# Long convolutions: the filter's last transform step split over two turns

## The chip, the cores and the metric

The kernel runs on all 8 cores of one Trainium2 chip. Every core runs the same program on its own inputs, with no exchange between cores. The time is that of the slowest core, in microseconds of device time.

## The reference

One layer of a hybrid backbone on 2048 latent and 128 context tokens of width 1024. The part that matters here is the Hyena group: two long convolutions one after the other over 512 channels, each with a filter as long as the sequence, computed through Fourier transforms.

```python
def fft_long_conv(u, k_f, bias):
    L = u.shape[1]
    U = jnp.fft.rfft(u, n=2 * L, axis=1)
    y = jnp.fft.irfft(U * k_f[None], n=2 * L, axis=1)[:, :L]
    return y + u * bias.astype(jnp.float32)

v, x1, x2 = jnp.split(hy, 3, axis=-1)
k_f = hyena_filter_fft(x.shape[1], ...)      # rfft of a filter made by a small MLP
z = x1 * fft_long_conv(v, k_f[:, 0], p['hy_bias'][0])
z = x2 * fft_long_conv(z, k_f[:, 1], p['hy_bias'][1])
```

Ahead of it stand the modulation, a norm, the input projection and a gated recurrence; behind it the output projection and a gated feed-forward network. All of it is float32.

## The kernel before

Three stages follow one another: `in_proj`, `hyena` and `tail`. The change is in `hyena`.

**Turns.** The 512 channels are four tiles of 128 (`ct`), and each tile goes through two convolutions (`order` 0 and 1), so there are eight turns, `turn = 2 * ct + order`, 0 to 7. The transform of length 4096 is made of two steps of length 64 as matmuls against tables, with an exchange between partitions through DRAM in the middle.

**The convolution's steps in a turn**, each cut into batches of one PSUM bank (512 columns):
- `turn_rows` 0 to 3: transposes of `v` (order 0) or of `z`, the result of the turn before (order 1); ScalarE copies them to `rows`.
- `first` 0 to 7: first transform step; ScalarE copies each into one of four slots of `hy_sent` and then issues the store to DRAM from its own queue (`first_send`). SyncE issues the read back, rearranged, into `hy_spectrum` (`first_fetch`, two batches behind).
- `second` 0 to 7: second step. It waits for all eight fetches. Its result is multiplied with the filter's spectrum (`f_re`, `f_im`, kept in `home`) by ScalarE, GpSimd and VectorE.
- `back1`, `turn_pairs`, `back2`: the inverse; `back2` ends with the bias on VectorE and the gating product on GpSimd, which writes `z`.

**The filter's steps**, made in turn t for turn t + 1: `taps` 0 to 7 (matmul, decay by VectorE), `f_first` 0 to 7 (copied and stored by ScalarE, `f_first_send`, and fetched by SyncE, `f_first_fetch`, into `f_spectrum`), and `f_second` 0 to 7, the filter's last transform step: 4 matmuls of 128 columns per batch; ScalarE copies the real half twice into `f_re` (two copies of 64x512), VectorE the imaginary half twice into `f_im`. Small work for the 128 context tokens (`ctx_...`) and late columns of the modulation (`ada`) is strewn in between.

**Order.** It is written out by hand as lists of (step, batch), and every engine walks the same list (`each_turn`): SyncE issues what concerns it, TensorE, ScalarE, GpSimd and VectorE likewise. An engine's queue is in order, so a waiting instruction holds what stands behind it. `BOTH` is the list of turns 1 to 6, `FIRST_TURN` that of turn 0, `ONLY_CONV` that of turn 7, which has no filter to make. `interleave` spreads several lists evenly over one another; `moved` puts the sends and fetches behind `first` and `f_first`. In a turn, `bulk_middle` is the place where SyncE loads the gates (and stores `z` in even turns), `bulk_last` that of the loads for the next tile.

**PSUM.** The convolution's batches go round four banks (`conv_bank`), the filter's round three (`filter_bank`). A batch waits until the batch four (or three) places ahead in its chain has been evicted.

In the order before, a middle turn starts with `turn_rows` and `first`, with `taps` 0 and 1 among them. Then come `bulk_middle`, `f_first` 0 to 5 mixed with `taps` 2 to 7, `second` with `f_first` 6 and 7, `back1`, and last `turn_pairs` and `back2` mixed with `f_second` 0 to 5; `f_second` 6, `ctx_filter` and `f_second` 7 close the turn.

## Time and profile before

| what | value |
|---|---|
| three timed runs | 1464.04, 1469.89, 1586.78 us (median 1469.89) |
| profiled execution | 1462.81 us |
| span of its slowest core (core 1) | 1461.0 us |
| spans of the eight cores | 1427.2 to 1461.0 us |
| busy in the span | TensorE 88%, its weight loads 74%, VectorE 60%, ScalarE 49%, GpSimd 28% |
| turns 0 to 7 of the `hyena` stage | about 578 to 1130 us of the span |

The span goes from the first to the last instruction of a core. Times inside it are microseconds from its start, durations of single instructions are those of the profiled execution. A TensorE that is busy all the time is not yet at its peak. In the rows below, PE is TensorE, DVE is VectorE, ACT is ScalarE, POOL is GpSimd and SP is SyncE; a "q" behind a name is that engine's queue issuing a DMA. A row of the windows view has the stretch and its length, then busy microseconds (and instructions) of TensorE, of its weight loads, of VectorE, ScalarE and GpSimd, then the granted TensorE clock as a share of full speed, the mean busy share of the 16 DMA engines, and what they moved in GB/s. A row of the timeline view has start and duration, and in brackets the idle time of the engine ahead of it with what ended it.

### The profile page before, as it was taken

The page shows a single profiled execution, that of the slowest core. Times are in us where ns is not written, and L with a number is a line of the kernel's source. Part 1 is how long each engine was busy: PE and PEld are TensorE (multiplying, and loading weights), DVE is VectorE, ACT ScalarE, POOL GpSimd, SP SyncE. Part 2 cuts the span into 40 slices and gives each one's busy share as a digit, 9 for nine tenths or more (in the row PEclk, how much of TensorE's full clock was granted, in tenths as well). Part 3 has the DMA queues.
Part 4 walks back from the last instruction along what each step waited for, and adds up shares of the span by engine and source line. Part 5 has one row for each costly group of instructions (what it writes and reads, how often), then busy time and mean ns, then how long its engine had stood idle before and what let it go on. Part 6 is the DMA issues. An engine that isn't in the chain of part 4 may idle for free. (4 is left out here: it accounts for less than half of the span.)

```text
span 1461.0 us, 20854 instructions; the slowest of 8 cores (1427.2 to 1461.0 us)
## 1 busy us (share of the span) xinstructions
PE 1278.9 (88%) x7908; PEld 1076.0 (74%) x7908; DVE 880.8 (60%) x1411; ACT 717.0 (49%) x1266; POOL 411.0 (28%) x376
## 2 busy tenths in 40 slices
PE   5588999999999957799989998998968967999987
PEld 1376777887786745687777877786848857999986
DVE  5677567675876753444435544453523866999843
ACT  4563452352443715466556656574644435555531
POOL 4354322423333200212021203130303466233211
PEclk9589999999999988999999999999888989999998
DMA  8630111111211099839393758556561422444451
GB/s 261 179 134 30 53 62 35 60 55 35 65 49 41 31 269 246 258 112 251 111 279 114 227 149 241 153 172 180 145 184 39 155 83 72 146 145 145 149 187 42
DMA packets 125459, 195.23 MB, mean 134 GB/s; under 512 B 16622, under 2 KB 87662, under 8 KB 121710
## 3 DMA queue, kind: packets, MB, share of 16 engines
q1 hardware_dynamic: 102608, 144.60, 34.1%
q10 hardware_dynamic: 22752, 49.29, 9.9%
q8 instruction: 64, 1.05, 0.3%
q14 instruction: 35, 0.29, 0.1%
HBM read 146.69 MB, written 46.96 MB: 133 GB/s over the span
## 5 line engine op out<-in xcount | busy, mean ns | idle before, releaser
L1538 POOL TENSOR_TENSOR early<-early,home 128x512 f32<-128x512 f32 x64 | 86.3, 1350 | 355.2 <-ACT early L1486 355.2
L1794 PE MATMUL tail_banks<-tail_in_hi,tail_w_split 128*128 128x272 f32 (+1 forms) x656 | 148.8, 317 | 0.8 <-POOL tail_w_split L1962 0.8
L976 PE MATMUL in_banks<-xh_rest,in_w_hi 128*128 128x512 f32 (+2 forms) x384 | 137.9, 359 | 0.0
L976 PE MATMUL in_banks<-xl_rest,in_w_hi 128*128 128x512 f32 (+2 forms) x384 | 135.2, 352 | 0.0
L976 PE MATMUL in_banks<-xh_rest,in_w_lo 128*128 128x512 f32 (+2 forms) x384 | 135.2, 352 | 0.0
L1588 DVE TENSOR_TENSOR hy_by_channel<-filter_bank,early 128x512 f32<-128x512 f32 x64 | 44.2, 691 | 130.1 <-PE filter_bank L1371 129.9
L443 ACT ACTIVATE padded<-in_banks 128x384 f32<-128x384 f32 (+1 forms) x80 | 33.9, 466 | 170.3 <-PE in_banks L976 76.1
L1794 PEld LDWEIGHTS tail_banks<-tail_in_hi,tail_w_split 128*128 128x128 f32 x656 | 112.6, 189 | 1.1 <-issue 1.0
L1794 PE MATMUL tail_banks<-tail_in_lo,tail_w_split 128*128 128x272 f32 (+1 forms) x328 | 103.9, 317 | 0.0
L1338 PE MATMUL conv_bank<-hy_spectrum,early 128*128 128x128 f32 x512 | 76.5, 302 | 26.8 <-DMA hy_spectrum<-swap_first_dram 23.8
L1338 PEld LDWEIGHTS conv_bank<-hy_spectrum,early 128*128 128x128 f32 x512 | 71.0, 214 | 37.3 <-issue 33.3
L1371 PEld LDWEIGHTS filter_bank<-early 128*128 128x128 f32 x512 | 66.6, 198 | 41.0 <-issue 29.1
L2059 DVE SCALAR_TENSOR_TENSOR ffn_hidden<-grid,tail_early,ffn_hidden 128x256 f32<-128x256 f32 x176 | 87.3, 496 | 7.7 <-ACT grid L1924 2.2
L1595 DVE COPY home<-filter_bank 64x512 f32<-64x512 f32 x64 | 44.4, 695 | 74.0 <-ACT home L1498 53.0
L1371 PE MATMUL filter_bank<-early 128*128 128x128 f32 x512 | 71.1, 284 | 19.9 <-PEq L330 13.8
L976 PE MATMUL in_banks<-xh_first,in_w_hi 128*128 128x512 f32 x160 | 69.8, 436 | 10.5 <-POOL in_w_lo L140 7.4
L976 PEld LDWEIGHTS in_banks<-xl_rest,in_w_hi 128*128 128x128 f32 x384 | 72.3, 188 | 8.8
L976 PEld LDWEIGHTS in_banks<-xh_rest,in_w_hi 128*128 128x128 f32 x384 | 72.2, 188 | 8.7
L976 PEld LDWEIGHTS in_banks<-xh_rest,in_w_lo 128*128 128x128 f32 x384 | 72.2, 188 | 8.7
L1383 PE MATMUL filter_bank<-f_spectrum,early 128*128 128x128 f32 x512 | 71.3, 285 | 6.8 <-issue 6.6
L1476 ACT ACTIVATE f_sent<-filter_bank 128x512 f32<-128x512 f32 x64 | 38.2, 597 | 70.4 <-PE filter_bank L1375 64.9
L138 POOL TENSOR_TENSOR in_w_hi<-in_w_whole,zero 128x1024 fp32r<-128x1024 f32 x20 | 41.5, 2074 | 111.0 <-PE in_banks L976 75.8
(251 smaller groups left out, 3305.0 us busy)
## 6 DMA issues: line engine op xcount, KB each, us to landing
swap_f_first_dram<-f_sent ACTq DMA_DIRECT2D x64, 256.0 KB, 6.6
f_spectrum<-swap_f_first_dram SPq DMA_DIRECT2D x64, 256.0 KB, 6.4
swap_first_dram<-hy_sent ACTq DMA_DIRECT2D x64, 256.0 KB, 4.3
hy_spectrum<-swap_first_dram SPq DMA_DIRECT2D x64, 256.0 KB, 5.9
tail_early<-w_up_in SPq DMA_DIRECT2D x29, 512.0 KB, 4.4
in_w_whole<-w_in_in SPq DMA_DIRECT2D x20, 512.0 KB, 4.1
home<-x_rows_in SPq DMA_DIRECT2D x17, 512.0 KB, 8.0
pre_dram<-in_result SPq DMA_DIRECT2D x8, 1088.0 KB, 5.1
```

The source lines that it names most:

```text
L138: nc.gpsimd.tensor_tensor(wb["hi"][:, u], wb["whole"][:], wb["zero"], ALU.add).then_inc(wb["hi_ready"], 1)
L443: last = nc.scalar.activation(padded[:, to:to + width], bank[:, first:first + width], ACT.Copy)
L976: last = pe.matmul(by_tile(out, b), weight[:, u, k], in_block(first, rest, b, k), start=(k == 0 and j == 0), stop=(k == KM - 1 and j == 2))
L1338: last = pe.matmul(four(bank)[:, q], second_t[:, g], spectrum[:, g], start=True, stop=True)
L1371: last = pe.matmul(four(bank)[:, q], hidden[:, rt * P:rt * P + P], w3[:, f_order(order, turn)], start=True, stop=True)
L1383: last = pe.matmul(four(bank)[:, q], second_t[:, 4 * j + q], f_spectrum[:, 4 * j + q], start=True, stop=True)
L1476: nc.scalar.activation(f_sent[:, j % 4].rearrange("p q c -> p (q c)"), filtered, ACT.Copy).then_inc(out[stage], 1)
L1538: nc.gpsimd.tensor_tensor(swapped[:, j % 2], swapped[:, j % 2], f_im[:, 4 * j:4 * j + 4], ALU.mult).then_inc(cross_ready, 1)
L1588: nc.vector.tensor_tensor(flat4(taps[:, j % 2]), filtered, flat4(decay[:, 4 * j:4 * j + 4]), ALU.mult).then_inc(out[stage], 1)
L1595: nc.vector.tensor_copy(to[64:128], filtered[64:128])
L1794: last = pe.matmul(out, weight[:, slot, i], value(k), start=(first and i == 0 and j == 0), stop=(final and i == tiles - 1 and j == 2))
L2059: last = nc.vector.scalar_tensor_tensor(out=lat, in0=grid[:, f % 2, dy:dy + OWN_LAT // GRID_W, dx:dx + GRID_W], scalar=tap_weight(f, dy, d ...
```

## The change

The eight batches of `f_second` for the next turn no longer all run at the end of a turn.
- `f_second` 0 to 3 stay at the end of turn t, mixed with `turn_pairs` and `back2`. `ctx_filter` closes the turn.
- `f_second` 4 to 7 run in turn t + 1, mixed with `turn_rows` 2 and 3 and `first`, ahead of `bulk_middle` (also in turn 7).
- `taps` 0 and 1, which stood among `turn_rows` and `first`, now stand behind `bulk_middle` in every turn; there all of `taps` and `f_first` 0 to 5 are mixed.

The new start of turns 1 to 7 is: `turn_rows` 0, 1, `first` 0, `f_second` 4, `first` 1, `turn_rows` 2, `first` 2, `f_second` 5, `first` 3, `turn_rows` 3, `f_second` 6, `first` 4, 5, 6, `f_second` 7, `first` 7, each `first` with its send and fetches as before. The end of a turn is: `turn_pairs` 0, 1, `f_second` 0, `ada` 3, `turn_pairs` 2, 3, `back2` 0, `f_second` 1, `turn_pairs` 4, `ada_turn` 3, `turn_pairs` 5, `back2` 1, `f_second` 2, `turn_pairs` 6, 7, `ctx_back`, `back2` 2, `f_second` 3, `back2` 3, `ctx_filter`.

The filter's chain of PSUM banks is no longer a list fixed per turn but the order in which the whole program walks the filter's batches (`filter_order`). SyncE's fetches into `f_spectrum` now also wait until TensorE has read all of it (`mm["f_second"]`). No operation is added or dropped.

```diff
--- before.py
+++ after.py
@@ -1091,7 +1091,6 @@
              + numbered("turn_pairs", 6, 7) + numbered("back2", 2, 3))
 FILTER_FIRST, FILTER_SECOND = one_ahead("taps", "f_first"), numbered("f_second", *range(8))
 CONV_CHAIN = CONV_FIRST + CONV_MIDDLE + CONV_LAST
-FILTER_CHAIN = FILTER_FIRST + FILTER_SECOND
 BATCHES = {"turn_rows": 4, "first": 8, "second": 8, "back1": 8, "turn_pairs": 8, "back2": 4, "taps": 8, "f_first": 8, "f_second": 8,
            "ctx_turn": 1, "ctx_forward": 1, "ctx_back": 1, "ctx_taps": 1, "ctx_filter": 1,
            "ada": LATE_PER_TURN, "ada_turn": LATE_PER_TURN}
@@ -1103,24 +1102,18 @@
 
 
 MOVED = ("first", "f_first")
-TAPS_IN_FIRST, IN_GAP = 2, 14
+SECOND_AHEAD, IN_GAP = 4, 14
 CTX_FORWARD = [("ctx_turn", 0), ("ctx_taps", 0), ("ctx_forward", 0)]
 SEND_FIRST = moved(CONV_FIRST, *MOVED)
-SEND_FIRST_AND_TAPS = moved(CONV_FIRST[:2] + FILTER_FIRST[:1] + CONV_FIRST[2:5] + FILTER_FIRST[1:2]
-                            + CONV_FIRST[5:], *MOVED)
+SEND_FIRST_AND_SECOND = moved(CONV_FIRST[:2] + interleave(CONV_FIRST[2:], FILTER_SECOND[SECOND_AHEAD:]), *MOVED)
 FILTER_ONCE = moved(interleave(FILTER_FIRST, [("ctx_taps", 0)]), *MOVED)
 WITH_FILTER = (CONV_MIDDLE[:2] + FILTER_FIRST[IN_GAP:IN_GAP + 1] + CONV_MIDDLE[2:3] + FILTER_FIRST[IN_GAP + 1:]
                + CONV_MIDDLE[3:4] + interleave(CONV_MIDDLE[4:], ada(1) + ada(2)))
-LAST_HALF = ([("bulk_last", 0)] + interleave(CONV_LAST, FILTER_SECOND[:6], ada(3) + [("ctx_back", 0)])
-             + interleave(FILTER_SECOND[6:], [("ctx_filter", 0)]))
-
-
-def from_taps(n):
-    return moved([("bulk_middle", 0)] + interleave(FILTER_FIRST[n:IN_GAP], CTX_FORWARD + ada(0)) + WITH_FILTER + LAST_HALF, *MOVED)
-
-
-FIRST_TURN, BOTH = from_taps(0), SEND_FIRST_AND_TAPS + from_taps(TAPS_IN_FIRST)
-ONLY_CONV = moved(CONV_FIRST + [("bulk_middle", 0), ("ctx_turn", 0), ("ctx_forward", 0)] + ada(0) + ada(1) + CONV_MIDDLE[:8]
+LAST_HALF = ([("bulk_last", 0)] + interleave(CONV_LAST, FILTER_SECOND[:SECOND_AHEAD], ada(3) + [("ctx_back", 0)])
+             + [("ctx_filter", 0)])
+FIRST_TURN = moved([("bulk_middle", 0)] + interleave(FILTER_FIRST[:IN_GAP], CTX_FORWARD + ada(0)) + WITH_FILTER + LAST_HALF, *MOVED)
+BOTH = SEND_FIRST_AND_SECOND + FIRST_TURN
+ONLY_CONV = SEND_FIRST_AND_SECOND + moved([("bulk_middle", 0), ("ctx_turn", 0), ("ctx_forward", 0)] + ada(0) + ada(1) + CONV_MIDDLE[:8]
                   + interleave(CONV_MIDDLE[8:] + CONV_LAST[:4], ada(2) + ada(3) + [("ctx_back", 0)]) + CONV_LAST[4:], *MOVED)
 
 
@@ -1205,7 +1198,11 @@
             for turn in range(2 * CT):
                 ct, order = divmod(turn, 2)
                 for stage, j in (FIRST_TURN if turn == 0 else BOTH if turn < 2 * CT - 1 else ONLY_CONV):
-                    batch(stage, j, ct, order, turn, turn + 1)
+                    batch(stage, j, ct, order, turn, turn if stage == "f_second" and j >= SECOND_AHEAD else turn + 1)
+
+        filter_order = []
+        each_turn(None, lambda stage, j, ct, order, turn, f_turn:
+                  filter_order.append((stage, j, f_turn)) if stage in ("taps", "f_first", "f_second") else None)
 
         def sends_before(stage, j, turn, f_turn):
 
@@ -1260,6 +1257,8 @@
                             sp.wait_ge(keep["result_stored"], stored_before(N_IN))
                             sp.wait_ge(keep["mixed_stored"], 32 * CT)
                             sp.wait_ge(keep["states_stored"], 16)
+                        if f_turn:
+                            sp.wait_ge(mm["f_second"], f_turn * 8)
                         sp.wait_ge(f_sent_done[j % 4], sends_before("f_first", j, turn, f_turn) * 16 + 16)
                         sp.dma_start(f_spectrum[SLOT_ROWS[j]:P:8],
                                      across(d["swap_f_first"][j])).then_inc(f_spectrum_loaded, 16)
@@ -1301,18 +1300,14 @@
                             pe.wait_ge(biased if before == "back2" else out[before], turn * BATCHES[before] + jb + 1)
                         elif turn:
                             pe.wait_ge(biased, turn * 4 - 3 + at)
-                    elif (stage, j) in FILTER_CHAIN:
-                        at = FILTER_CHAIN.index((stage, j))
+                    elif (stage, j, f_turn) in filter_order:
+                        at = filter_order.index((stage, j, f_turn))
                         bank = filter_bank[:, at % 3]
-                        before, jb = FILTER_CHAIN[at - 3 if at >= 3 else 21 + at]
                         if at >= 3:
-                            pe.wait_ge(out[before], f_turn * 8 + (jb + 1))
+                            before, jb, fb = filter_order[at - 3]
+                            pe.wait_ge(out[before], fb * 8 + jb + 1)
                             if before == "f_second":
-                                pe.wait_ge(re_ready, f_turn * 9 + (jb + 2))
-                        elif turn is not None:
-                            pe.wait_ge(out[before], f_turn * 8 + (jb - 7))
-                            if before == "f_second":
-                                pe.wait_ge(re_ready, f_turn * 9 + (jb - 7))
+                                pe.wait_ge(re_ready, fb * 9 + jb + 2)
                     four = lambda t: t.rearrange("p (q c) -> p q c", q=4)
                     if stage == "turn_rows":
 
@@ -1448,7 +1443,7 @@
                 def batch(stage, j, ct, order, turn, f_turn):
                     at = CONV_CHAIN.index((stage, j)) if (stage, j) in CONV_CHAIN else 0
                     bank = conv_bank[:, at % 4, :]
-                    filtered = filter_bank[:, FILTER_CHAIN.index((stage, j)) % 3] if (stage, j) in FILTER_CHAIN else None
+                    filtered = filter_bank[:, filter_order.index((stage, j, f_turn)) % 3] if (stage, j, f_turn) in filter_order else None
                     if stage == "first_send":
                         act.wait_ge(out["first"], turn * 8 + j + 1)
                         nc.scalar.dma_start(d["swap_first"][j], sent[:, j % 4]).then_inc(sent_done[j % 4], 16)
@@ -1556,7 +1551,7 @@
                 def batch(stage, j, ct, order, turn, f_turn):
                     at = CONV_CHAIN.index((stage, j)) if (stage, j) in CONV_CHAIN else 0
                     bank = conv_bank[:, at % 4, :]
-                    filtered = filter_bank[:, FILTER_CHAIN.index((stage, j)) % 3] if (stage, j) in FILTER_CHAIN else None
+                    filtered = filter_bank[:, filter_order.index((stage, j, f_turn)) % 3] if (stage, j, f_turn) in filter_order else None
                     bias = params[:, bass.ds(ct + (hb0 + order * CT), 1)]
                     flat4 = lambda t: t.rearrange("p q c -> p (q c)")
                     if stage == "second":
```

## Rows read from the trace of the kernel before

**Rows 1.** The page: busy time, share of the span and instructions of TensorE.
```profile
PE 1278.9 (88%) x7908; PEld 1076.0 (74%) x7908; DVE 880.8 (60%) x1411; ACT 717.0 (49%) x1266; POOL 411.0 (28%) x376
```

**Rows 2.** Windows by turn: us, busy by engine (count), clock, DMA share, GB/s.
```profile
643.44:710.45 67.01, 63.04 (x495) 52.55 (x494) 32.93 (x59) 42.19 (x81) 12.02 (x12) 1.00 0.63 177
710.45:783.88 73.43, 64.65 (x496) 54.28 (x495) 33.69 (x59) 42.18 (x81) 15.90 (x12) 0.95 0.67 194
...
923.34:993.15 69.81, 64.67 (x496) 54.18 (x495) 32.93 (x59) 42.66 (x82) 12.02 (x12) 0.98 0.57 170
...
1066.39:1130.20 63.81, 47.99 (x339) 41.15 (x337) 15.66 (x33) 28.75 (x55) 13.40 (x11) 0.80 0.42 127
```

**Rows 3.** TensorE's waits in turns 1 to 7: total us, times, longest.
```profile
PE conv_bank L1338 <- DMA hy_spectrum<-swap_first_dram: 23.8, 6, 6.4
```

**Rows 4.** TensorE's timeline (start, us, idle before): second step, turns 1, 2, 5, 7.
```profile
669.21 2.02 PE L1338 MATMUL conv_bank<-hy_spectrum,early 128*128 128x128 f32 x16
...
742.06 3.75 PE L1338 MATMUL conv_bank<-hy_spectrum,early 128*128 128x128 f32 x16 [5.59 <-DMA hy_spectrum<-swap_first_dram]
...
950.28 2.02 PE L1338 MATMUL conv_bank<-hy_spectrum,early 128*128 128x128 f32 x16 [1.42 <-DMA hy_spectrum<-swap_first_dram]
...
1092.49 6.58 PE L1338 MATMUL conv_bank<-hy_spectrum,early 128*128 128x128 f32 x32 [5.29 <-DMA hy_spectrum<-swap_first_dram]
```

**Rows 5.** Windows of turns 1, 2 and 7, cut at the last send.
```profile
657.69:669.21 11.52, 10.27 (x76) 7.69 (x75) 4.81 (x14) 4.03 (x8) 0.00 (x0) 1.00 1.01 289
710.45:725.09 14.64, 13.62 (x63) 8.14 (x61) 3.46 (x5) 8.88 (x18) 0.00 (x0) 1.00 0.53 160
725.09:742.06 16.97, 10.12 (x75) 7.69 (x75) 5.38 (x13) 4.03 (x8) 0.00 (x0) 0.94 0.97 280
...
1079.50:1092.49 12.99, 4.04 (x40) 2.86 (x41) 1.91 (x8) 0.83 (x3) 0.00 (x0) 0.57 1.03 255
```

**Rows 6.** SyncE's queue in turn 2, and DMA issues of turns 1 to 7.
```profile
733.34 1.00 SPq L1226 DMA_DIRECT2D early<-pre_dram  x1
...
early<-pre_dram SPq DMA_DIRECT2D x6, 1088.0 KB, 11.5
```

**Rows 7.** Timeline of TensorE around the start of turn 2.
```profile
709.56 1.06 PE L1383 MATMUL filter_bank<-f_spectrum,early 128*128 128x128 f32 x8
...
713.18 1.95 PE L1330 MATMUL conv_bank<-early 128*128 128x512 f32 x4 [0.77 <-issue]
...
726.17 1.16 PE L1371 MATMUL filter_bank<-early 128*128 128x128 f32 x8 [1.32 <-ACT f_sent L1476]
```

**Rows 8.** Timeline of TensorE and GpSimd, `back2` 2, end of turn 0.
```profile
636.30 1.90 PE L1361 MATMUL conv_bank<-back_table,hy_spectrum 128*128 128x64 f32 x16
638.03 1.11 PE L1383 MATMUL filter_bank<-f_spectrum,early 128*128 128x128 f32 x8
...
639.06 1.28 POOL L1548 TENSOR_TENSOR hy_z<-early 128x512 f32<-128x512 f32 x1 [2.72 <-DVE early L1576]
```

**Rows 9.** Timeline of ScalarE from the end of turn 1 into turn 2.
```profile
711.07 0.31 ACT L1515 ACTIVATE home<-home 1x128 f32<-1x128 f32 x1
...
711.87 0.59 ACT L1495 ACTIVATE home<-filter_bank 64x512 f32<-64x512 f32 x1
712.48 1.08 ACT L1463 ACTIVATE early<-conv_bank 128x512 f32<-128x512 f32 x2
714.31 0.60 ACT L1470 ACTIVATE hy_sent<-conv_bank 128x512 f32<-128x512 f32 x1 [0.74 <-PE conv_bank L1330]
...
715.37 0.60 ACT L1470 ACTIVATE hy_sent<-conv_bank 128x512 f32<-128x512 f32 x1 [0.47 <-PE conv_bank L1330]
...
724.46 0.60 ACT L1470 ACTIVATE hy_sent<-conv_bank 128x512 f32<-128x512 f32 x1 [1.84 <-DMA swap_first_dram<-hy_sent]
```

**Rows 10.** Span of core 7, and its TensorE's wait for the same fetch.
```profile
core 7: 1456.4 us, clock 0.943
...
PE conv_bank L1338 <- DMA hy_spectrum<-swap_first_dram: 13.7, 5, 6.6
```

## The prediction

> **What bounds the kernel now.** I first read the page and the spans of the cores. TensorE is busy for most of the span [rows 1], and the slowest core decides the time, so everything below is read on core 1. The change only touches the long-convolution stage. That stage has eight turns, and cutting it at the first row transpose of each turn gives the table of [rows 2]. Turn 1 takes 67.0 us and stands for the odd turns 1 and 3, turn 2 takes 73.4 and stands for the even turns 2, 4 and 6, and the last turn takes 63.8. TensorE is busy for about 63 to 65 us of a full turn whichever it is, so an odd turn is bound by TensorE's own work. An even turn has some 6 us more, and the list of waits [rows 3] says what they are: 23.8 us in which the second step waits for the fetch of `hy_spectrum`.
>
> The starts of the second step place those 23.8 us [rows 4]. In turn 1 it starts at 669.21 with no wait. In turn 2 it starts at 742.06 after 5.59 us of waiting, in turn 5 after 1.42 and in turn 7 after 5.29. The 11.5 us that are left of the 23.8 lie nearly all in turns 4 and 6, which repeat turn 2. Measured from the turn's start, the second step begins at 25.8 us in turn 1, 31.6 in turn 2, 26.9 in turn 5 (950.28 against a start of 923.34, [rows 2]) and 26.1 in turn 7.
>
> That wait ends a chain with two parts, and [rows 5] cuts turns 1, 2 and 7 at their boundary, the issue of the last send. The first part goes from the turn's start to that issue: 14.64 us in turn 2, 14.25 in turn 1 (643.44 to 657.69), 13.11 in turn 7 (1066.39 to 1079.50). It is paced by ScalarE, which evicts every `first` and issues its send. The second part is the exchange through memory: 16.97, 11.52 and 12.99 us, in which the DMA engines are 97 to 103% busy. Turn 2's exchange is the longest, and it is also the one beside which the queue of SyncE starts a 1088 KB load of gates [rows 6]; in odd turns the code loads only the core's own window there, 402 of 2176 columns. Turn 7 has no filter work, and still waits.
>
> So the order of limits is: TensorE in odd turns; ScalarE and then DMA in even turns and in the last.
>
> **Part by part.** I count a turn from its first row transpose.
>
> *The end of a turn loses four `f_second`.* One `f_second` takes TensorE's queue from 709.56 to the turn's start at 710.45 [rows 2, 7], 0.89 us, so four are 3.6 us. In this part TensorE runs without gaps, so the 3.6 us come off whole, in each of the turns 0 to 6. ScalarE's two evictions per batch and VectorE's two go too, but both lie beside TensorE there. What comes late next? In odd turns `turn_rows` 0 transposes `z`, which needs GpSimd's product of `back2` 2. That product is finished 4.04 us after `back2` 2 started (636.30 to 639.06 + 1.28, [rows 8]). After the change `back2` 2 is followed by `f_second` 3, `back2` 3 and `ctx_filter`, then `turn_rows` 0: 1.73 for a `back2` (636.30 to 638.03), about 0.95 for the `f_second`, 1.73 again and about 0.9, which is 5.3 us. The cover shrinks from some 7.1 us to 5.3 and still holds, with 1.3 us to spare. I cost it at nothing. If it were gone, the turn would lose what is missing of 4.04 us.
>
> *The start gains four `f_second` and loses `taps` 0 and 1, which move behind `bulk_middle`.* Before the second step TensorE then has 3.6 us more work in all. If TensorE is what the second step waits for, this gives back exactly the 3.6 us saved. Only a turn where TensorE idles before the second step can gain.
>
> *ScalarE's chain to the last send* [rows 7, 9]. This is the term that decides. Before, ScalarE began the row copies 2.03 us after the turn's start, since it still evicted `f_second` 7. After the change only the five small copies of `ctx_filter` are ahead, which end 0.9 us after the turn's start today (711.07 + 0.31); I allow 0.7 more for a `ctx_filter` that now ends right at the start, so I put the row copies at 1.6. `first` 0 can start 0.7 later (713.18 against 712.48), at 2.3, and is evicted 1.1 after that, at 3.4. From there ScalarE is never out of work: eight `first` with their sends at 1.05 each (714.31 to 715.37), two row copies at 0.5, four `f_second` at two evictions of 0.59 each, 1.18. Together 8.4 + 1.0 + 4.7 = 14.1. The last `first` begins at 3.4 + 14.1 - 1.05 = 16.5 and its send goes out at 17.1. Against 14.64, 14.25 and 13.11 that is 2.5, 2.9 and 4.0 us later. One thing is already won in this sum: the wait of 1.84 us ahead of the last eviction (a slot of `hy_sent` whose store had not landed) is gone, because the sends are now 1.9 us apart on average instead of 1.5.
>
> *TensorE up to the second step.* It waits longer for the row copies at the start (it arrives at 0.9, goes on at 2.3: 1.4 against 0.77), briefly for `turn_rows` 3, and about 0.9 us ahead of `f_first` 0, whose bank holds `f_second` 7 until ScalarE has evicted it. Today a `taps` waits for ScalarE there, 1.32 us in turn 2 [rows 7]. So TensorE is ready for the second step at 25.8 + 3.6 + about 0.2 = 29.6.
>
> *The exchange after the last send.* No row shows it with the sends further apart. Upper end: the bytes and what competes with them are unchanged, so it takes what it took, 16.97 in even turns. Lower end: the 11.5 of turn 1, which has no large load beside it. The earlier sends and fetches have had 2.5 us more to drain, which argues for less than 16.97; the 1088 KB load still starts right behind the last fetch, which argues against 11.5. I take 15.0. For turn 7 I take 12.5, between 11.5 and 13.0.
>
> About that upper end, *DMA: Bandwidth & Descriptors* of the Trainium skill, section "Issuing engines are not separate DMA queues", says that transfers started from ScalarE and from SyncE run on the same 16 engines and interleave. By this rule spacing the sends creates no capacity, and the last fetch competes with the gates' load and the filter's sends as today. It speaks against the relief I assume. The trace agrees with it so far: 97 to 103% busy in every exchange. What it would give is the first rival.
>
> *The wait added on SyncE.* Each filter fetch now also waits for TensorE's `f_second`. Queued behind are the filter's fetches and the loads of `bulk_last`. The first filter fetch goes out behind the gates' load (733.34 + 1.00, [rows 6]), about 23.9 us after the turn's start, and `f_second` 7 is through TensorE at about 13. Nothing. The filter banks keep their rotation by three, 24 batches per filter.
>
> **The sum.**
> - Turn 0 has the old start and the short end: -3.6.
> - Turns 1 and 3: second step at 29.6 instead of 25.8, end -3.6: +0.2 each. Turn 5: 29.6 instead of 26.9: -0.9. Together -0.5.
> - Turns 2, 4, 6: 17.1 + 15.0 = 32.1 instead of 31.6, end -3.6: -3.1 each, -9.3.
> - Turn 7: 17.1 + 12.5 = 29.6 instead of 26.1: +3.5. It pays for four `f_second` and has no shorter end.
>
> This gives -9.9 us on core 1. Core 7 stands 4.6 us behind core 1 and waits for `hy_spectrum` 13.7 us where core 1 waits 23.8 [rows 10], so it has less to gain and may become the slowest. I take -9. The profiled execution has 1462.81 us around a span of 1461.0. Made against it, the forecast is 1454. It and the two lower timed runs, 1464.04 and 1469.89, have a mean of 1465.6, and the median of the timed runs is the highest of these, so I put the forecast at 1457.
>
> **Rivals.**
> - *No relief in the exchange.* Even turns: 17.1 + 16.97 = 34.1 instead of 31.6, end -3.6: -1.1 each. Turn 7: 30.1, +4.0. Sum -3.6 - 0.5 - 3.3 + 4.0 = -3.4, a time of 1462. For it: the DMA engines are saturated and the bytes stay. Against: before the last send they are only half busy (0.53), so there is room to drain earlier. 18%.
> - *Full relief.* TensorE becomes the bound of the even turns too: 29.6 instead of 31.6, -5.6 each. Turn 7 at 28.6, +2.5. Sum -3.6 - 0.5 - 16.8 + 2.5 = -18.4, 1447. Against it stands the 1088 KB. 12%.
> - *Slower: ScalarE's chain, in the first part of the turn.* If each of the four `f_second` also makes ScalarE wait once for TensorE, at the 0.5 us of the wait ahead of an eviction in [rows 9], the last send goes out at 19.1. With unrelieved exchanges odd turns then start the second step 1.2 later net each, even turns lose 0.9 net each, turn 7 loses 6.0: -3.6 + 3.6 + 2.7 + 6.0 = +8.7, 1474. The sum of the turns changes sign when the last send goes out later than 17.9 us after the turn's start. For it: 14.1 us of gapless ScalarE work is my assumption. Against: TensorE runs ahead of ScalarE by up to four banks there. 15%.
> - The half does move, but not to where TensorE idles: the idle time is behind the last `first`, and only two `taps` are added there. That is why I see no case with the whole 23.8 us gone.
>
> **Chances.** The likeliest case (-5 to -14) gets 55%. A change of 2%, 29 us, is about what a measurement of this kernel can tell from none, and no case reaches it: faster by over 2%: 2%; within 2%: 97%; slower: 1%. The range holds the likeliest case, no relief and nearly all of full relief, and goes far enough towards the slower one: 1446 to 1473.
>
> **What would show it.** Right: the gap between the last `f_second` and `ctx_filter` at a turn's end is gone, and second step to next turn's start is 3.6 us shorter (38 us instead of 41.8). The last send leaves at about 17.1 us after the turn's start and no eviction of `first` waits for a store. Even turns 70 us, odd turns 67, the last one 67. Wrong: a last send at 16 or at 19; a wait for GpSimd's `z` ahead of `turn_rows` 0; an exchange of even turns outside 13 to 17 us; a new wait of `f_second` 0 for `f_spectrum`.

## The result and the profile after

The change makes the kernel faster by about 1%. Measured right after the prediction, its time was 0.9883 of the kernel before, with a 95% interval of 0.9836 to 0.9929 (medians 1448.74 and 1466.97 us). Measured once more on another occasion it was 0.9931, interval 0.9894 to 0.9969. The ratios leave out, on both sides, executions in which the cores of one die show a lower granted clock and run some per cent longer. The forecast of 1457 against 1465.6 is 0.994. It lies just outside the first interval and inside the second. The profiled execution took 1448.91 us where the kernel before had 1462.81.

The profile lists the spans of all cores. First those of the kernel after, whose slowest core is now core 7; it answers to [rows 10]:

```profile
core: us from the first to the last instruction, mean granted TensorE clock
core 0: 1419.0 us, clock 0.954
core 1: 1431.1 us, clock 0.952
core 2: 1432.4 us, clock 0.945
core 3: 1443.4 us, clock 0.940
core 4: 1434.0 us, clock 0.946
core 5: 1444.8 us, clock 0.940
core 6: 1427.8 us, clock 0.952
core 7: 1447.1 us, clock 0.939
```

Core 1, on which the prediction was made, fell from 1461.0 to 1431.1 us. Core 7 fell from 1456.4 to 1447.1. The mean of the eight cores fell from 1444.6 to 1435.0, by 9.7 us. One core in one execution is too little to judge a change of 1% by, as these numbers show, so below I use means over the eight cores of a profiled execution wherever a turn's length is compared.

The windows of core 1 by turn, 1 to 7, answer to [rows 2]. The columns are the same, but turn 7 is cut elsewhere: here it ends where the next stage's first matmul starts, in [rows 2] 5.6 us earlier, with the last matmul of `back2`:

```profile
637.41:706.30 68.89, 64.31 (x495) 54.16 (x494) 33.05 (x60) 42.13 (x79) 13.31 (x13) 0.98 0.57 173
706.30:775.49 69.19, 64.70 (x495) 53.74 (x494) 34.77 (x59) 42.18 (x79) 14.30 (x11) 0.97 0.72 206
775.49:841.90 66.41, 62.84 (x496) 52.67 (x495) 33.02 (x60) 42.13 (x79) 13.29 (x13) 1.00 0.61 179
841.90:909.17 67.27, 62.97 (x496) 52.74 (x494) 34.76 (x59) 42.13 (x79) 14.30 (x11) 1.00 0.71 212
909.17:975.57 66.40, 62.83 (x496) 52.67 (x494) 33.04 (x59) 42.13 (x79) 13.28 (x13) 1.00 0.61 179
975.57:1041.97 66.40, 62.83 (x496) 52.68 (x495) 34.77 (x59) 42.13 (x79) 14.32 (x11) 1.00 0.65 179
1041.97:1108.99 67.02, 48.73 (x371) 41.91 (x370) 22.14 (x44) 35.53 (x68) 16.02 (x16) 0.82 0.44 135
```

Cut as here, turn 7 of the kernel before is:

```profile
1066.39:1135.83 69.44, 48.00 (x340) 41.19 (x338) 17.98 (x38) 31.76 (x61) 14.76 (x15) 0.78 0.43 130
```

So on this core the last turn became 2.4 us shorter, not longer (69.44 to 67.02 us).

Even and odd turns are now nearly alike, and three turns share one length, 66.4 us. TensorE's busy time in turns 1 to 6 is what it was, 63 to 65 us. The 73 us of the even turns in [rows 2] are gone, and the list of TensorE's waits on the same core says what went with them. These are lines of the kernel after; the second answers to [rows 3], which had 23.8 us there:

```profile
PE filter_bank L1370 <- ACT home L1490: 6.8, 6, 2.0
...
PE conv_bank L1333 <- DMA hy_spectrum<-swap_first_dram: 2.0, 1, 2.0
...
PE filter_bank L1378 <- DMA f_spectrum<-swap_f_first_dram: 0.3, 1, 0.3
```

The only wait for `hy_spectrum` left on this core is that of the last turn. New at the top is a wait of `f_first` for ScalarE's eviction of `f_second`.

Cutting turn 3 and turn 7 of core 1 at the last send, as [rows 5] did, shows where the second step's start now comes from:

```profile
775.49:792.34 16.85, 15.23 (x85) 10.61 (x84) 6.93 (x11) 12.65 (x25) 1.28 (x1) 1.00 0.53 160
792.34:804.26 11.92, 11.92 (x87) 8.97 (x85) 5.47 (x13) 4.07 (x8) 0.00 (x0) 1.00 0.96 272
1041.97:1058.82 16.85, 12.89 (x67) 8.35 (x65) 5.55 (x8) 12.66 (x25) 1.27 (x1) 0.98 0.54 151
1058.82:1069.06 10.24, 4.55 (x40) 3.27 (x41) 1.91 (x8) 0.83 (x3) 0.00 (x0) 0.50 0.92 259
```

The last send leaves 16.85 us after the turn's start. Behind it TensorE is busy for 11.92 of 11.92 us and then starts the second step. On this core the stretch is 11.91 or 11.92 us in each of the turns 1 to 6. So it is no longer the exchange that is read here but TensorE's own work behind ScalarE's last send. In turn 7, with little such work, the exchange itself shows: 10.24 us, where [rows 5] had 12.99.

ScalarE's chain in turn 3 of core 1 answers to [rows 9]. The timeline's columns are as there:

```profile
776.89 1.05 ACT L1458 ACTIVATE early<-conv_bank 128x512 f32<-128x512 f32 x2
778.69 0.60 ACT L1465 ACTIVATE hy_sent<-conv_bank 128x512 f32<-128x512 f32 x1 [0.76 <-PE conv_bank L1325]
779.32 0.33 ACTq L1449 DMA_DIRECT2D swap_first_dram<-hy_sent  x1
779.70 0.59 ACT L1489 ACTIVATE home<-filter_bank 64x512 f32<-64x512 f32 x1 [0.41 <-PE filter_bank L1378]
780.30 0.59 ACT L1490 ACTIVATE home<-filter_bank 64x512 f32<-64x512 f32 x1
780.92 0.60 ACT L1465 ACTIVATE hy_sent<-conv_bank 128x512 f32<-128x512 f32 x1
```

`first` 0 is evicted 3.2 us after the turn's start (778.69 against 775.49; 3.4 was forecast), and the two evictions of an `f_second` follow without a gap. On no core does an eviction of `first` wait for a store.

The cover of `z`, [rows 8], held. On core 7 GpSimd's product of `back2` 2 in turn 0 ends 1.3 us before `turn_rows` 0 starts at 642.63:

```profile
640.03 1.27 POOL L1543 TENSOR_TENSOR hy_z<-early 128x512 f32<-128x512 f32 x1 [2.73 <-DVE early L1571]
```

**When the data is in place.** The start of the second step tells of the exchange only where TensorE waits. The trace also has the landing of each fetch. The following table has, from the start of a turn, the last send and the landing of the last fetch into `hy_spectrum`, means over the eight cores, and in brackets the time between them:

| kernel | odd turns | even turns | turn 7 |
|---|---|---|---|
| before | 13.8, 25.1 (11.3) | 13.7, 26.7 (13.0) | 13.1, 25.0 (11.8) |
| taps moved only (experiment 1) | 13.3, 24.7 (11.4) | 13.4, 26.0 (12.6) | 13.3, 26.3 (13.0) |
| two `f_second` moved (experiment 7) | 14.5, 25.3 (10.7) | 15.0, 27.0 (12.0) | 14.5, 27.5 (12.9) |
| the change | 17.1, 26.3 (9.2) | 17.4, 27.9 (10.5) | 16.9, 26.1 (9.3) |
| six `f_second` moved (experiment 6) | 19.3, 27.6 (8.3) | 19.8, 28.9 (9.1) | 19.2, 28.4 (9.2) |
| before, sends spaced (experiment 5) | 18.1, 27.0 (8.9) | 18.1, 27.5 (9.4) | 18.1, 26.9 (8.7) |
| split, behind the last `first` (experiment 3) | 12.6, 22.5 (9.9) | 13.2, 23.5 (10.4) | 12.9, 22.8 (9.9) |

In the change the last send leaves 3.3 to 3.7 us later, but the data is in place only 1.2 us later. TensorE has 3.6 us more to do before it needs the data. That difference is what takes the waits away.

### The profile page after: what moved, and what is told of

Read it like the earlier page. It is cut to its first block and busy times, and to the rows that moved or that the text cites. A ratio compares the mean times of both kernels' runs of the same rounds, so it can differ in the third digit from the quotient of the medians.

```text
span 1447.1 us, 20910 instructions; the slowest of 8 cores (1419.0 to 1447.1 us)
## 1 busy us (share of the span) xinstructions
PE 1280.0 (88%) x7908; PEld 1078.1 (75%) x7908; DVE 886.0 (61%) x1411; ACT 717.0 (50%) x1266; POOL 409.1 (28%) x376
## 5 line engine op out<-in xcount | busy, mean ns | idle before, releaser
L1590 DVE COPY home<-filter_bank 64x512 f32<-64x512 f32 x64 | 44.4, 694 | 132.3 <-PE filter_bank L1378 75.0
L1366 PE MATMUL filter_bank<-early 128*128 128x128 f32 x512 | 70.2, 283 | 14.5 <-PEq L330 14.5
L1378 PEld LDWEIGHTS filter_bank<-f_spectrum,early 128*128 128x128 f32 x512 | 65.9, 197 | 21.5 <-issue 19.4
L1333 PE MATMUL conv_bank<-hy_spectrum,early 128*128 128x128 f32 x512 | 70.7, 286 | 6.8 <-DVE hy_spectrum L1561 4.4
L1378 PE MATMUL filter_bank<-f_spectrum,early 128*128 128x128 f32 x512 | 70.4, 283 | 7.1 <-issue 6.4
L1333 PEld LDWEIGHTS conv_bank<-hy_spectrum,early 128*128 128x128 f32 x512 | 64.9, 198 | 15.7 <-issue 9.4
L1471 ACT ACTIVATE f_sent<-filter_bank 128x512 f32<-128x512 f32 x64 | 38.2, 597 | 75.0 <-PE filter_bank L1370 72.7
```

The lines of the kernel that those rows point to most:

```text
L1333: last = pe.matmul(four(bank)[:, q], second_t[:, g], spectrum[:, g], start=True, stop=True)
L1366: last = pe.matmul(four(bank)[:, q], hidden[:, rt * P:rt * P + P], w3[:, f_order(order, turn)], start=True, stop=True)
L1378: last = pe.matmul(four(bank)[:, q], second_t[:, 4 * j + q], f_spectrum[:, 4 * j + q], start=True, stop=True)
L1471: nc.scalar.activation(f_sent[:, j % 4].rearrange("p q c -> p (q c)"), filtered, ACT.Copy).then_inc(out[stage], 1)
L1590: nc.vector.tensor_copy(to[64:128], filtered[64:128])
```

## The experiments

All ratios are against the kernel before, run on the same chip. The following table is worked out from the profiled execution of each kernel: the start of each turn (its first `turn_rows`) and of its second step are read from TensorE's timeline on each of the eight cores, and their means taken. "start" is from the turn's start to the second step, "end" from there to the next turn. "waits" is the wait of a core's TensorE for `hy_spectrum` and for `f_spectrum` in turns 1 to 7, mean of the cores. All in us. In the rows of experiments 2 and 3 a few cores (0, 1, 6 and 7 in the first run of 2, 4 and 5 in 3) had a mean granted clock of 0.92 to 0.93 where the others had 0.94 to 0.95, with turn 1 near 80 us; over the other cores alone the sums of turns 1 to 7 are 468.6 (split only) and 481.6 (split, behind the last `first`). Each row is one execution. How far one execution differs from another is seen in turn 7, which is the same program in the kernel before and in experiments 1 and 4: 68.4, 71.2 and 72.0 us.

| kernel | odd turns: start, end | even turns: start, end | turn 7: start, whole | turns 1 to 7 | waits |
|---|---|---|---|---|---|
| before | 25.4, 42.2 | 27.1, 42.7 | 25.1, 68.4 | 480.6 | 10.9, 2.6 |
| the change | 29.0, 38.3 | 29.7, 38.3 | 26.3, 70.4 | 476.2 | 2.5, 1.2 |
| the change again | 28.9, 38.2 | 29.7, 38.0 | 26.0, 70.2 | 474.4 | 2.5, 0.7 |
| taps moved only | 25.7, 42.3 | 26.7, 43.0 | 26.4, 71.2 | 484.5 | 8.7, 3.4 |
| split only | 29.2, 39.3 | 29.2, 38.2 | 26.6, 69.8 | 477.6 | 2.7, 1.0 |
| split only again | 28.4, 38.1 | 29.0, 39.0 | 26.6, 69.6 | 473.0 | 3.4, 2.4 |
| split, behind the last `first` | 31.0, 38.8 | 31.6, 37.7 | 25.7, 68.4 | 485.6 | 0.0, 0.0 |
| before, gates late | 25.5, 42.5 | 25.3, 44.4 | 26.9, 72.0 | 485.3 | 10.7, 5.4 |
| before, sends spaced | 29.7, 41.4 | 29.9, 41.7 | 27.3, 71.6 | 499.9 | 1.4, 0.9 |
| six `f_second` moved | 31.3, 37.9 | 31.7, 35.8 | 28.8, 70.8 | 481.0 | 1.5, 0.0 |
| two `f_second` moved | 26.3, 40.0 | 27.7, 40.7 | 27.6, 72.1 | 476.2 | 8.4, 2.2 |

Not in the "turns 1 to 7" column is turn 0, whose end is 3.6 us shorter in the change (37.6 instead of 41.2 us).

**1. Only the taps are moved.** The split is undone, `taps` 0 and 1 stay behind `bulk_middle`.

```diff
-SEND_FIRST_AND_SECOND = moved(CONV_FIRST[:2] + interleave(CONV_FIRST[2:], FILTER_SECOND[SECOND_AHEAD:]), *MOVED)
+SEND_FIRST_AND_SECOND = SEND_FIRST
-LAST_HALF = ([("bulk_last", 0)] + interleave(CONV_LAST, FILTER_SECOND[:SECOND_AHEAD], ada(3) + [("ctx_back", 0)])
-             + [("ctx_filter", 0)])
+LAST_HALF = ([("bulk_last", 0)] + interleave(CONV_LAST, FILTER_SECOND[:6], ada(3) + [("ctx_back", 0)])
+             + interleave(FILTER_SECOND[6:], [("ctx_filter", 0)]))
```

> Only the taps are moved: taps 0 and 1 go behind bulk_middle, all eight f_second stay at the end of the turn as before. Theory A (the gain comes from moving four f_second out of the gapless end of a turn, and their ScalarE copies space the sends of first so that the exchange after the last send becomes shorter): the taps do nothing for it. The last send stays at 14 to 15 us after the turn's start, the second step still waits for its fetch in even turns (5 to 7 us on the slow cores, 3 to 5 with 1.8 us more TensorE work ahead of it), no turn's end gets shorter than 41.2 us; time within 0.3% of before. Rival B (what counts is more TensorE work behind the last first): the two taps give half of the whole effect, 0.994 of before or less, and the waits for hy_spectrum of the slowest core fall from 24 to under 12 us.

0.9952, interval 0.9896 to 1.0008: not distinguishable from before, and not from rival B's 0.994 either; theory A's 0.3% is missed by a little. The profile decides. No end is shorter than 41.2 us, the turns are not shorter in sum (484.5 against 480.6), and the waits are nearly those of before. The slowest core waited 11.0 us for `hy_spectrum`, under rival B's mark, but it also waited 6.6 us for `f_spectrum`:

```profile
PE conv_bank L1333 <- DMA hy_spectrum<-swap_first_dram: 11.0, 3, 7.0
PE filter_bank L1378 <- DMA f_spectrum<-swap_f_first_dram: 6.6, 1, 6.6
```

Cores 1 and 3 waited 13.9 and 12.4 us for `hy_spectrum`. The taps don't bring the gain.

**2. Only the split.** `taps` 0 and 1 stay among `first`, `f_second` 4 to 7 come there too.

```diff
+TAPS_AMONG_FIRST = [x for x in SEND_FIRST_AND_SECOND]
+TAPS_AMONG_FIRST.insert(TAPS_AMONG_FIRST.index(("first", 5)), ("taps", 0))
+TAPS_AMONG_FIRST.insert(TAPS_AMONG_FIRST.index(("first_fetch", 5)), ("taps", 1))
...
-BOTH = SEND_FIRST_AND_SECOND + FIRST_TURN
+FIRST_TURN, BOTH = from_taps(0), TAPS_AMONG_FIRST + from_taps(2)
```

> Only the f_second are split over two turns: f_second 4 to 7 stand among first as in the change, and taps 0 and 1 stay among first too. Theory A: as the change, 0.988 of before; the last send at 16.9 to 17.6 us, turns of 66.4 us where nothing is late, no slot of hy_sent is waited for. Rival B: the taps are missing behind bulk_middle, so TensorE waits for hy_spectrum in even turns again, 2 us each, and the time lies between before and the change, 0.993 or more.

0.9822, interval 0.9742 to 0.9902. The waits are as few as in the change (2.7 us against 2.5). The split brings the gain, and the taps need not move for it.

**3. The half placed where TensorE idles.** `f_second` 4 to 7 stand behind the last `first`.

```diff
-SEND_FIRST_AND_SECOND = moved(CONV_FIRST[:2] + interleave(CONV_FIRST[2:], FILTER_SECOND[SECOND_AHEAD:]), *MOVED)
+SEND_FIRST_AND_SECOND = SEND_FIRST + FILTER_SECOND[SECOND_AHEAD:]
```

> f_second 4 to 7 stand behind the last first of the next turn instead of among first. ScalarE then sends as closely as in the kernel before. Theory A (spacing the sends relieves the exchange): the last send at 13 to 15 us with slot waits of 1 to 2.5 us as before, and in even turns 16 to 18 us from it to the second step, which starts at 30 to 32 us with waits of 1 to 4 us where the change has none; 0.990 to 0.995 of before. Rival C (spacing does nothing; TensorE simply has 3.6 us more to do before the second step, wherever it stands): no wait for hy_spectrum in any turn, second step at 28.8 us, and the last turn 2 to 3 us shorter than in the change; 0.985 to 0.988 of before.

0.992, interval 0.9874 to 0.9966. Neither theory had it right: C had the missing waits and the last turn (68.4 us against 70.4 and 70.2), A the start of the second step in even turns and the time. Turn 2 of core 1, cut at its last send, and the first matmul of its second step:

```profile
699.18:711.74 12.56, 11.29 (x54) 6.98 (x53) 1.05 (x2) 7.94 (x17) 0.00 (x0) 1.00 0.53 175
711.74:729.71 17.97, 16.65 (x118) 12.77 (x117) 11.33 (x22) 8.86 (x16) 0.00 (x0) 1.00 0.99 268
```

```profile
729.71 1.50 PE L1333 MATMUL conv_bank<-hy_spectrum,early 128*128 128x128 f32 x12
```

The last send leaves early, at 12.56 us. From it to the second step it is 17.97 us, inside theory A's 16 to 18. But that agreement is luck, for there is no wait for the fetch: TensorE is busy with 16.65 us of work, and the data was in place 9.8 us after the last send. TensorE waits for ScalarE instead, which takes 1.18 us to evict what TensorE makes in 0.89:

```profile
713.46 1.13 PE L1378 MATMUL filter_bank<-f_spectrum,early 128*128 128x128 f32 x8 [1.03 <-ACT home L1490]
```

So placed here, the half covers the exchange completely, in every turn of every core, and yet the turns are longer (68.2 us where nothing is late, against 66.4). Behind the last send TensorE idles for 1.3 us, where in the change it has no gap; the rest of the 1.8 us was not taken apart.

Two things in this run bear on the argument. First, the exchange is short although the sends are as close as before: 9.9 us in odd and 10.4 in even turns from the last send to the landing, against 11.3 and 13.0. `f_first` now starts later, so the first filter send leaves 7.5 us after the last send instead of 1.1, and before the landing there are 1.8 filter sends instead of 5.7 (means over cores and turns 1 to 6). Less traffic beside the exchange may thus be a second way to shorten it, besides spacing; in the change it plays hardly a part, since there the first filter send leaves 1.2 us after the last send. It can't be all of it here, since turn 7, without filter sends, is shorter too (9.9 against 11.8). Second, the mean of the cores hardly gained: 1445.6 us over the executions of the ratio, against 1445.0 before. What fell is the distance of the slowest core above that mean, from 17 to 11 us. Waits for DMA at zero are not the goal by themselves; here they only brought the cores closer together.

**4. The gates' load moved behind `second` 0**, in the kernel before.

```diff
-    return moved([("bulk_middle", 0)] + interleave(FILTER_FIRST[n:IN_GAP], CTX_FORWARD + ada(0)) + WITH_FILTER + LAST_HALF, *MOVED)
+    return moved(interleave(FILTER_FIRST[n:IN_GAP], CTX_FORWARD + ada(0)) + WITH_FILTER[:1] + [("bulk_middle", 0)] + WITH_FILTER[1:]
+                 + LAST_HALF, *MOVED)
```

> The kernel before with bulk_middle (the load of the gates and the store of z) moved behind second 0 in turns 0 to 6, nothing else. Rival D (the even turns are longer because the 1088 KB load competes with the last fetch): from the last send to the second step 11.5 to 13 us in even turns instead of 16 to 18, the waits for hy_spectrum of the slowest core fall from 24 to 8 us or less, 0.988 to 0.992 of before. Theory A (closely spaced sends make the backlog): exchanges of even turns stay at 15 us or more and the time within 0.3% of before.

1.0041, interval 0.9975 to 1.0107: no gain. Of the exchange rival D was right and theory A wrong: from the last send to the second step it is 12.1 us in the mean of the even turns (13.4 before), not 15 or more. Of the time rival D was wrong. The even turns do start their second step earlier, at 25.3 us instead of 27.1, so the load did lengthen the exchange. What is saved there comes back at their end, 44.4 instead of 42.7. Turn 2 of core 7 shows both, the second step without a wait and then the first `f_second`:

```profile
727.31 1.95 PE L1339 MATMUL conv_bank<-hy_spectrum,early 128*128 128x128 f32 x16
...
752.78 2.05 PE L1384 MATMUL filter_bank<-f_spectrum,early 128*128 128x128 f32 x8 [3.84 <-DMA f_spectrum<-swap_f_first_dram]
```

The wait for `f_spectrum` doubled from 2.6 to 5.4 us. The DMA work of an even turn is one backlog with two deadlines, the second step and `f_second` 0, and moving a load from ahead of the first to ahead of the second pays at the second.

**5. The sends spaced, nothing moved.** The kernel before, with idle work on ScalarE in four places. The copies' result isn't used.

```diff
+                        if turn and j in (0, 2, 3, 6):
+                            act.wait_ge(out["ctx_back"], turn + 1)
+                            for i in range(3):
+                                nc.scalar.activation(ctx_tmp[:], second_t[:, 0:2], ACT.Copy).then_inc(filler_done, 1)
+                                act.wait_ge(filler_done, ((turn - 1) * 4 + (0, 2, 3, 6).index(j)) * 3 + i + 1)
```

> The kernel before, with three more ScalarE copies of 128x256 (some 1.2 to 1.4 us) behind the sends of first 0, 2, 3 and 6 in turns 1 to 7; their result is not used. No f_second and no taps are moved, so only the sends get further apart. Theory E (the exchange ends when its bytes are through, counted from the first send): the last send leaves 3 to 4 us later, at 16.5 to 18 us, and the second step hardly moves: below 28 us in odd turns, 25 to 27.5 in turn 7, not above 32 in even turns, slot waits gone; time within 0.6% of before. Theory F (the exchange has its length behind the last send, as the prediction had it): second step at 28.5 us or later in odd turns, 29 to 31 in turn 7, 33 to 35 in even turns of the slow cores, 15 to 20 us more in all, 1.010 or more.

One execution: 1473.15 us against 1456.24 for the kernel before beside it, 1.012. Each theory is right in one part. In even turns theory F is wrong: the last send leaves 4.4 us later (18.1 us against 13.7 in the mean) and the second step starts at 29.9 us in the mean, not at 33. The data was in place at 27.5 us, 0.8 later than before. The waits for DMA are nearly gone, 1.4 and 0.9 us. In odd turns theory E is wrong: the second step starts at 29.7 instead of 25.4. But it isn't the exchange that is late there: the data was in place at 27.0 us. TensorE waits for ScalarE, in turn 1 of core 1 like this:

```profile
645.01 1.96 PE L1331 MATMUL conv_bank<-early 128*128 128x512 f32 x4 [0.77 <-issue]
655.47 1.96 PE L1331 MATMUL conv_bank<-early 128*128 128x512 f32 x4 [3.22 <-ACT early L1469]
661.38 1.16 PE L1372 MATMUL filter_bank<-early 128*128 128x128 f32 x8 [1.23 <-ACT f_sent L1482]
```

and 11.2 us after the last send the second step begins. That is the other limit of a turn's start: ScalarE's chain to its last send, and behind it a fixed piece of TensorE work, 11.2 us in the kernel before and 11.9 in the change. Spacing by itself costs; it pays only where TensorE's work moves with it.

**6. Six `f_second` moved instead of four.**

```diff
-SECOND_AHEAD, IN_GAP = 4, 14
+SECOND_AHEAD, IN_GAP = 2, 14
```

> The change with six of the eight f_second moved into the next turn (SECOND_AHEAD 2 instead of 4). Theory E: the last send at 19.2 us, the second step at 30.6 to 31.5 us bound by TensorE, end parts of 35.9 us, waits for hy_spectrum and f_spectrum no larger than in the change (2.5 and 1.2 us, mean of the cores), turns of 66.4 to 67.5 us; between 0.985 and 0.993 of before. Theory F: the second step waits in every turn, 31 us or later in odd turns and 34 in turn 7, turns of 68 us and more; above 0.995.

One execution: 0.992 (1445.16 against 1456.24 us). The second step starts at 31.3 us in odd and 31.7 in even turns, and the ends are 35.8 where nothing is late. In turn 7 the second step starts at 28.8, 2.5 us later than in the change, and the sum of turns 1 to 7 is 5 to 7 us above that of the change. ScalarE's chain (last send at 19.2 us at the earliest) adds more to the start than the end loses: the shortest turns are 67.0 us, against 66.4.

**7. Two `f_second` moved.** `SECOND_AHEAD` is 6.

> The change with two of the eight f_second moved (SECOND_AHEAD 6). Theory E: TensorE has 1.8 us more instead of 3.6 us more ahead of the second step, so the waits come half back: mean of the cores for hy_spectrum and f_spectrum together between the change's 3.7 and the 13.5 us of before, some 7; end parts 39.4 us; 0.990 to 0.996 of before. If instead any spacing at all were enough, the waits would be as in the change, below 4 us.

One execution: 0.997 (1451.55 against 1456.24 us), just outside the expected range. The shortest turns are 65.5 us, shorter than the change's 66.4, since ScalarE's chain is short again. But the waits, 8.4 and 2.2 us, are nearly those of before, 10.9 and 2.6. So in this execution the waits came back by more than half, and spacing of any size is not enough. Even so turns 1 to 7 are as short in sum as in the change (476.2 us), and only the end of turn 0 gained less (39.4 us against 37.6). One of the two cores that wait most here, core 3:

```profile
PE conv_bank L1333 <- DMA hy_spectrum<-swap_first_dram: 13.9, 4, 6.2
```

**8. The change again.**

> The change once more, on the same chip as the next kernel. 0.984 to 0.993 of before. The second step is held by two things only, ScalarE's chain to the last send plus 11.9 us of TensorE work behind it, or the arrival of the last fetch: in the profile the second step starts 11.9 us behind the last send in nearly all turns 1 to 6 of all cores, and turns with nothing late take 66.4 us.

0.9931, interval 0.9894 to 0.9969. The stretch of 11.9 us stands in most turns, 42 of 48, though an even turn of core 1 still had a wait of 4.9 us for the fetch. The waits are rarer in the change, not impossible.

**9. The split alone again**, on the same chip as 8.

> The split alone, taps 0 and 1 still among first. If ScalarE's chain plus the TensorE work behind it sets the start of the second step, two taps fewer behind the last send make it 11.35 instead of 11.9 us: turns of 65.8 us, 0.6 us less in each of six turns, 3 to 4 us less than the change in the same run, 0.981 to 0.991 of before. If the two taps are needed to cover the exchange, it is slower than the change.

0.9905, interval 0.9874 to 0.9935, median 1444.34 us against the change's 1452.72. Turn 5 of core 0, cut at the second step, shows the shorter start:

```profile
903.87:932.07 28.20, 27.01 (x169) 19.56 (x168) 12.32 (x24) 16.69 (x33) 1.28 (x1) 1.00 0.70 208
932.07:969.70 37.63, 35.68 (x328) 33.10 (x327) 20.61 (x36) 25.41 (x46) 12.05 (x12) 1.00 0.56 160
```

28.20 instead of 28.77, a turn of 65.8 us. The sum of turns 1 to 7 is 1.4 us less than in the change, since the waits took part of it back. Both ratios of this kernel are below those of the change, but the intervals overlap. Of the versions tried it has the lowest ratios; that it is faster than the change is likely and not shown.

## Why the prediction was right, and where it was off

**The bounds of the three kinds of turn** were read rightly for core 1. What I missed was in the rows of the other cores: there even turns lost time at `f_second` 0, which waited up to 5.3 us for `f_spectrum`. On core 0 of the kernel before this is the largest wait:

```profile
PE filter_bank L1383 <- DMA f_spectrum<-swap_f_first_dram: 9.2, 2, 5.3
PE conv_bank L1338 <- DMA hy_spectrum<-swap_first_dram: 6.7, 5, 4.6
```

In the change it is less (mean of the cores 1.2 and 0.7 us against 2.6), and the sum had no term for it. In experiment 1, without the split, it was 3.4, so one us of it is within what executions differ by.

**The end loses 3.6 us.** Right: turn 0's end went from 41.2 to 37.6 us on every core, and ends of 37.63 stand in most turns. In some odd turns it is one to two us more.

**The cover of `z` holds.** Right, with the 1.3 us forecast. **The new wait on SyncE costs nothing.** No run isolates it; the list of SyncE's waits in the change has none for TensorE's `f_second`.

**The last send at 17.1 us.** Right: 16.85 where nothing ahead of it is late, in odd and even turns and in turn 7; 17.1 and 17.4 in the mean of all odd and all even turns.

**TensorE ready at 29.6.** It was 28.8. I took the old start plus 3.6 us and added waits. What sets it is ScalarE's chain plus 11.9 us of work behind it, 16.85 + 11.92. It was already so before, 13.3 + 11.2 us on the quick cores, which I didn't look at. The steps for odd turns come out at +0.2 each in the forecast and at -0.3 to -0.5 in the mean of the cores.

**The exchange after the last send, 15.0 us in even turns and 12.5 in turn 7.** This is the step that was mis-sized. To the landing it measured 10.5 us in the mean of the even turns, in 21 of 24 at most 11.9, in the others 12.0, 15.3 and 16.9; and in turn 7 9.3 us in the mean, 10.1 on core 1. Even turns outside 13 to 17 us were one of my own signs of being wrong, and it came. So even turns went from 69.8 to 68.0 and 67.6 us in the mean of the cores, and on core 1 by 4.2, 5.1 and 6.8 us where 3.1 was forecast. Experiment 5 shows the same without any `f_second` moved: with the last send 4.4 us later, the data was in place at 27.5 us in even turns, 0.8 later than before. The last send's time was the wrong mark to count from, since what was sent before it has drained further when it leaves later. Counting from the first send is not exact either: to the landing it is 22.4 us in even turns before, 23.8 in the change and 23.1 in experiment 5.

This bears on the rule that I weighed against my own sum, of *DMA: Bandwidth & Descriptors* of the Trainium skill, section "Issuing engines are not separate DMA queues": all transfers run on the same 16 engines. Nothing here speaks against the rule, and the two exchanges of core 1 above have shares of 0.96 and 0.92. My inference from it, that the exchange can't get shorter behind a later last send, failed. The engines are also less full than before: between last send and second step, over all cores and turns 1 to 7, the share was 0.94 or more before and goes down to 0.77 in the change. No relief, the first rival, is out. Full relief, held at 12%, is nearer to what came: its 29.6 us for the second step in even turns was met (29.7 in the mean), its 28.6 for turn 7 was still too late.

**Turn 7 costs 3.5 us.** Not shown. On core 1 it became 2.4 us shorter. In the mean of the cores it went from 68.4 to 70.4 and 70.2 us, but the same program as before took 71.2 and 72.0 in experiments 1 and 4. Its second step starts about 1 us later although its last send leaves nearly 4 us later; the mean wait of 4.2 us that stood there fell to 1.5.

**The slower rival** needed the last send later than 17.9 us on turns that are then bound by it. Experiments 5 and 6 went there, with 18.1 and 19.3. The first is slower than before by 17 us, but it has no shorter ends to pay with. The second is still faster than before (0.992), since its exchange got shorter too, 9.1 us in even turns, and its ends are shorter by another 1.8 us.

**The sum.** -9.9 was forecast on core 1, and core 1 moved by 29.9 us, of which 24.4 lie in the turns (turn 0's end 3.6, turns 1 to 7 20.8). That core had been the unluckiest of its execution. In the mean of the cores it is -3.6 and -4.4 (-6.2 in the second run), 8 to 10 us. That this is close to my 9.9 is partly luck: the terms were read on core 1, where the even turns gave 16.2 us instead of 9.3 and turn 7 gave 2.4 instead of costing 3.5, and the mean of the cores has less of both. The two ratios, 0.9883 and 0.9931, are -17 and -10 us. My -9 is below both; the first is outside the likeliest case (-5 to -14), next to full relief (-18.4).

**Open.** Why a given core in a given execution meets a late fetch and another doesn't: the same turn of the same kernel waits 5 us on one core and none on the next. Nothing here separates the traffic of the cores. Open too is why the exchange of experiment 3 is short behind sends that are not spaced; the later filter sends are a reading that no run isolates.

## What to carry to other kernels

Where transfers are saturated, look up when the last one lands, and don't add an old exchange time to a new last send: here a last send 3.3 to 3.7 us later moved the landing by 1.2 us. A turn that alternates between two bounds gains by moving work from its gapless part to ahead of the point where it waits, as long as the work's other engine (here ScalarE's evictions) has room in that place; the amount may matter: over the cores' mean, four of eight gave 8 to 10 us in the `hyena` stage, two gave 6 and six gave 5, the last two in one execution each, which is not enough to rank them. And a load moved away from one deadline should be followed to the next.

## What the runs showed beyond that

- In the last turn of core 1 the clock was granted at 1.2 GHz (0.50) for the whole 10.24 us from last send to second step; in the 16.85 us before, TensorE had been busy for 12.89.
- The time is that of the slowest core, and the waits also set how far it stands above the mean. Over the executions of the ratios the slowest core stood 14 to 17 us above the mean of its cores in the kernel before and 9 to 11 us in the change, while the mean itself fell by about 9 us (1444.9 to 1435.9 in the second measurement).
- Spread over the cores, the wait for the same fetch in the kernel before was 3.2 to 23.8 us in one execution. The slowest core's profile shows the worst case of that execution, not the usual one.
